# One plain column chunk of the output projection turned into a seven-product one, in a fused encoder layer on one core

## The chip, the cores and the metric

The kernel runs on one core of one Trainium2 chip. The metric is device time in microseconds (us) of the whole kernel; lower is better. Engines are named as in the profile: PE (TensorE), DVE (VectorE), ACT (ScalarE), POOL (GpSimd), SP (the queue that issues all loads and stores).

## The reference, cut to what matters

The layer normalizes x, runs four mixers, merges their outputs by sigmoid gates, projects the merged tensor with w_o (2048 by 2048), adds it to x, and runs a SwiGLU feed-forward block. The change lies in the projection with w_o:

```
merged = sum over branches b of sigmoid(h @ w_gate[b] + b_gate[b]) * y_b      # 512 x 2048
x = x + rms_norm(merged @ w_o, norm_mix_post)
```

Everything is float32. The kernel gets near that precision from float16 products: each weight and each activation is split into a high and a low half, and high*high + high*low + low*high are added up.

## The kernel before, in words

Activations lie transposed: 128 channels on the partitions, 512 positions along the row. A weight matrix is worked through in column chunks of 256 columns. One chunk is four stage loads of 512 KB (quarters of the chunk: two halves of the contraction by two halves of the columns), which SP issues in program order into eight slots of `stage`; a slot is loaded again when the DVE has made the low half of what was in it (`FREED`).

A weight **unit** is 128x1024 values. `hi(u)` on ACT (line 631) writes its high half into a ring of four `wq` slots, `lo(u)` on DVE (line 1119) its low half, and PE then multiplies with it. Each engine works strictly in the order in which its program is written; they meet by semaphores (`hi_ready`, `lo_ready`, `unit_done`, `sums_made`, `t_made`, `t_hi`, `t_lo`).

There are two kinds of chunk:

- A **plain chunk** has 4 units. `plain_tile` issues 24 matmuls of 512 columns for each unit (lines 1978 to 1980), from the merged tiles as they are.
- A **Strassen chunk** has 7 units and forms the same 256 columns from seven half-wide products of 24 matmuls of 256 columns each (`strassen`, lines 1985 to 1987). For it the DVE makes four sums of weight quarters (`make_s3`, `make_s2`, `make_s1`, `make_s4`; lines 1136, 1142, 1147, 1152), ACT copies three products out of PSUM (`keep_product`, line 824), and the DVE adds them up (`c22_c21`, `c12_c11`). Four of the seven products read sums of the activations, `tset`, and three read the activations themselves.

The sums of the merged activations (`tset`, 8 pairs of tiles) are made pair by pair: `m_sums(i)` is five DVE instructions (line 1557 and lines 1167 to 1173), `t_high_merged(i)` one of ACT (line 852), `m_t_low(i)` one of DVE (line 1177). Pairs 0 to 2 are summed while the gates are still computed; pair 7 is complete only when the last merged tile is. So `m_sums(3)` to `m_sums(7)` and all eight `m_t_low` stand on the DVE behind the gates, beside the projection's first chunks.

The projection has 8 chunks. The first `PLAIN_O` = 2 are plain, and the other six are Strassen chunks, each with the same order of products; before the first of these PE waits for the whole `tset` (line 2294: `pe.wait_ge(t_lo, 2 * KP)`). The DVE's order beside the plain chunks is written out by hand (lines 1602 to 1627), as is ACT's (lines 854 to 892). After a plain tile ACT squares it (`norm_tile`, line 865), and POOL adds the squares up (line 604). SP also loads x again into `res` (line 416, two loads of 2 MB), ahead of chunk `PLAIN_O` of w_o and only after PE has finished the last gate branch (`unit_done` at `U_O`).

Of the kernel before, what the change touches and what calls it, by code (L numbers as in the profile page):

```python
# [14 lines left out]
P = 128  # L15
# [4 lines left out]
KP = KT // 2  # L20
# [43 lines left out]
UW = KP * P  # L64
# [4 lines left out]
PAIRS = KT // 2  # L69
C_D, C_B, C_AV, C_AU, C_C = 0, 4, 7, 9, 11  # L70
BRANCHES = (3, 1, 0, 2)
PLAIN_O, PLAIN_FFN = 2, 4
PIECES = (8, 7, 7)
PIECE_AT = (0, 8, 15)
NX = len(PIECES) * PAIRS
# [34 lines left out]
def strassen_units(cs, width=UW, order=range(7)):  # L110
    u, q = len(UNIT_AT), len(FREED)
    UNIT_AT.extend([(q, q + 2, q + 2, q, q + 1, q + 3, q + 3)[i] for i in order])
    UNIT_SUMS.extend([(0, 0, 4 * cs + 2, 4 * cs + 3, 4 * cs + 1, 0, 4 * cs + 4)[i] for i in order])
    UNIT_W.extend((width,) * SU)
    FREED.extend((u + 4, u + 5, u + 7, u + 7))


for _ in range(N_IN):
# [9 lines left out]
for c in range(PLAIN_O, PAIRS):  # L128
    if c >= PAIRS - 4:
        plain_units((UW,))  # L130
    assert len(UNIT_AT) == O_UNIT[c]
    strassen_units(CS_O + c - PLAIN_O)
assert len(UNIT_AT) == U_F
for _ in range(PLAIN_FFN - 1):
    plain_units((UW,) * 4)
# [62 lines left out]
def block_program(nc, x, w_in, w_gate, w_branch, w_c, w_o, w_ffn_in, w_ffn_out, vecs_d, rows_d, ws_d,  # L198
                  out, x2_spill, t_spill, y_spill):
    with ExitStack() as ctx:  # L200
# [414 lines left out]
        def _(act):  # L615
            def hi(u):

                q = UNIT_AT[u]
                if UNIT_SUMS[u]:
                    act.wait_ge(sums_made, UNIT_SUMS[u])  # L620
                else:
                    act.wait_ge(landed[SLOT[q]], LANDS[q])
                if u in E_UNIT:
                    dst = wq_e[:, E_UNIT.index(u), 0, 0:UNIT_W[u]]
                elif 4 <= u < 8:
                    dst = wq_t[:, u - 4, 0, 0:UNIT_W[u]]
                else:
                    dst = wq[:, WSLOT[u], 0, 0:UNIT_W[u]]
                    if u >= RING:
                        act.wait_ge(unit_done, DONE[WPREV[u]])  # L630
                nc.scalar.activation(dst, stage[:, SLOT[q], 0:UNIT_W[u]], ACT.Copy, scale=WSCALE).then_inc(hi_ready, 1)  # L631
# [187 lines left out]
            def keep_product(u, cs, i):  # L819

                act.wait_ge(unit_done, DONE[u])
                if cs >= 1:
                    act.wait_ge(c_read, 3 * (cs - 1) + (3, 3, 2)[i])
                nc.scalar.activation(copies[:, i, :], psum[:, Q1, 0:HS], ACT.Copy).then_inc(copied, 1)  # L824
# [34 lines left out]
            def norm_tile(u, dst, gain, j, sums):  # L859

                t = j % 2
                act.wait_ge(unit_done, DONE[u])
                if t == 0 and sums > 0:
                    act.wait_ge(osq_used, 2 * sums)
                nc.scalar.activation(squares[:, t, :], psum[:, t, :], ACT.Square, scale=UNSCALE).then_inc(osq_ready, 1)
                nc.scalar.activation(dst[:, j, :], psum[:, t, :], ACT.Copy,
                                     scale=vecs[:, gain + j:gain + j + 1]).then_inc(evicted1 if t else evicted0, 1)
# [9 lines left out]
            t_high_merged(5)  # L877
            hi(u + 6)
            t_high_merged(6)
            hi(u + 7)  # L880
            norm_tile(u + 3, mix, V_POST, 1, 0)
            t_high_merged(7)
            hi(u + 8)
            hi(u + 9)
            norm_tile(u + 5, mix, V_POST, 2, 1)
            hi(u + 10)
            act.wait_ge(osq_used, 2 * PLAIN_O - 1)
            keep_product(O_UNIT[PLAIN_O], CS_O, 1)
            hi(u + 11)
            norm_tile(u + 7, mix, V_POST, 3, 1)  # L890
            act.wait_ge(m_lo, KT)
            act.wait_ge(t_lo, 2 * KP)

# [9 lines left out]
            def o_chunk(c):  # L903
                u, cs = O_UNIT[c], CS_O + c - PLAIN_O
                v = O_UNIT[c + 1] if c + 1 < PAIRS else U_F
                if c > PLAIN_O:
                    keep_product(u, cs, 1)
                    hi(u + 3)
                    mixed(c - 1, cs - 1, 0)
                hi(u + 4)  # L910
                hi(u + 5)
                keep_product(u + 2, cs, 0)
                hi(u + 6)
                if v - 1 in E_UNIT:
                    hi(v - 1)
                hi(v)
                if c == PLAIN_O:
                    act.wait_ge(osq_used, 2 * PLAIN_O)
                keep_product(u + 4, cs, 2)
                hi(v + 1)  # L920
                hi(v + 2)
                mixed(c, cs, 1)
# [182 lines left out]
        def _(dve):  # L1105
# [3 lines left out]
            def lo(u):  # L1109

                q, w = UNIT_AT[u], UNIT_W[u]
                if u in E_UNIT:
                    slot = wq_e[:, E_UNIT.index(u)]
                elif 4 <= u < 8:
                    slot = wq_t[:, u - 4]
                else:
                    slot = wq[:, WSLOT[u]]
                dve.wait_ge(hi_ready, u + 1)
                V.scalar_tensor_tensor(out=slot[:, 1, 0:w], in0=stage[:, SLOT[q], 0:w], scalar=WSCALE,  # L1119
                                       in1=slot[:, 0, 0:w], op0=ALU.mult, op1=ALU.subtract).then_inc(lo_ready, 1)  # L1120
# [11 lines left out]
            def make_s3(u, cs):  # L1132
                a, c, d, b = quarters(u)
                for q in (UNIT_AT[u], UNIT_AT[u] + 1):
                    dve.wait_ge(landed[SLOT[q]], LANDS[q])
                V.tensor_tensor(c, a, c, ALU.subtract).then_inc(sums_made, 1)

            def make_s2(u, cs):
                a, c, d, b = quarters(u)
                dve.wait_ge(lo_ready, u + 2)  # L1140
                dve.wait_ge(sums_made, 4 * cs + 1)
                V.tensor_tensor(d, d, c, ALU.subtract).then_inc(sums_made, 1)  # L1142

# [7 lines left out]
                dve.wait_ge(lo_ready, u + 6)  # L1151
                V.tensor_tensor(b, b, d, ALU.subtract).then_inc(sums_made, 1)

            def c22_c21(u, cs):
                dve.wait_ge(unit_done, DONE[u + 3])
                dve.wait_ge(copied, 3 * cs + 3)
                V.tensor_tensor(cb[:, 1, 0:HS], psum[:, Q3, 0:HS], copies[:, 2, :], ALU.add).then_inc(c_read, 1)  # L1157
                V.tensor_tensor(cb[:, 1, HS:S], psum[:, Q2, 0:HS], copies[:, 2, :], ALU.add).then_inc(c_read, 1)
# [392 lines left out]
            def m_sums(i):  # L1551

                t = t_m[i % 3]
                dve.wait_ge(m_lo, 2 * i + 2)
                if i >= 3:
                    dve.wait_ge(t_lo, KP + i - 2)
                V.tensor_tensor(t.rearrange("p (h r) s -> p h r s", h=2), merged[:, :, :, i, 0, :], merged[:, :, :, i, 1, :],
                                ALU.add).then_inc(dve_step, 1)
                dve.wait_ge(dve_step, step.up())
                sum_halves(t)  # L1560

            def m_t_low(i):
                t_low(i, t_m[i % 3], KP + i + 1)
# [41 lines left out]
            m_t_low(1)  # L1605
            m_sums(4)
            m_t_low(2)
            lo(U_O + 4)
            m_sums(5)
            m_t_low(3)  # L1610
            lo(U_O + 5)
            m_sums(6)
            m_t_low(4)
            lo(U_O + 6)
            m_sums(7)
            m_t_low(5)
            lo(U_O + 7)
            u = O_UNIT[PLAIN_O]
            make_s3(u, CS_O)
            m_t_low(6)  # L1620
            lo(u)
            m_t_low(7)
            lo(u + 1)
            make_s2(u, CS_O)
            make_s1(u, CS_O)
            lo(u + 2)
            lo(u + 3)

            def o_chunk(c):
                u, cs = O_UNIT[c], CS_O + c - PLAIN_O  # L1630
                v = O_UNIT[c + 1] if c + 1 < PAIRS else U_F
                following = (v, cs + 1) if c + 1 < PAIRS else None
                lo(u + 4)
                lo(u + 5)
                make_s4(u, cs)
                if following:
                    make_s3(*following)
                lo(u + 6)
                if v - 1 in E_UNIT:
                    lo(v - 1)  # L1640
                lo(v)
                if c > PLAIN_O:
                    dve.wait_ge(evicted0, E_O + c)
                    dve.wait_ge(evicted1, E_O + c)
                c22_c21(u, cs)
                lo(v + 1)
                if following:
                    make_s2(*following)
                    make_s1(*following)
                lo(v + 2)  # L1650
                c12_c11(u, cs)
                lo(v + 3)
# [317 lines left out]
        def _(pe):  # L1970
# [238 lines left out]
            def strassen(s, u, cs, first=False, units=0, chunks=0, turn=None):  # L2209
# [23 lines left out]
                pe.wait_ge(c_read, at(3 * cs + 1, 3 * chunks, turn))  # L2233
                product(u + 6, Q3, lambda i: s[:, 0, 1, i], False)

            pe.wait_ge(consts_ready, 4)
            pe.wait_ge(ident_ready, 1)
            keep_clock(14)
# [46 lines left out]
            for c in range(PLAIN_O):  # L2285
# [5 lines left out]
                    plain_tile(u, 0, merged, wq)  # L2291
                pe.wait_ge(evicted1, E_O + c)
                plain_tile(u + 2, 1, merged, wq)
            pe.wait_ge(t_lo, 2 * KP)
            for c in range(PLAIN_O, PAIRS):
                strassen(merged, O_UNIT[c], CS_O + c - PLAIN_O)
            keep_clock(8)
            gathered_with_last()
# [193 lines left out]
```

## Time and profile before

| what | value |
|---|---|
| time, median of 3 runs | 2451.66 us (2450.83 to 2452.64) |
| the profiled execution, its own time | 2452.05 us |
| its span, first to last instruction | 2450.2 us |
| PE busy | 2430.8 us, 99% of the span |
| DVE busy | 2127.4 us, 87% |
| ACT busy | 1174.6 us, 48% |
| granted TensorE clock, mean | 0.998 |

The profiled execution is 1.85 us longer than its span, and 0.39 us above the median. "Busy" of PE includes the modelled end of each matmul; how fast it works is read from the starts of two matmuls that follow each other. In the rows, a bracket at the end of a line says how long the engine sat idle before it and what ended that.

### The profile page before, as it was taken

To read this page: it belongs to the slowest core of one execution; us is meant where nothing else is said; L and a number is where in the kernel's file an instruction comes from. 1 tells how busy PE (TensorE), PEld (TensorE's weight loads), DVE (VectorE), ACT (ScalarE), POOL (GpSimd) and SP (SyncE) were. 2 spreads that over 40 slices of the span, in tenths; PEclk is the share of its full clock that TensorE was granted. 3 is DMA by queue.
4 is the path that set the end of the run, shared out by engine and by line. 5 is a ranking of instruction groups with operands and counts; after the bars stand their busy time and mean duration, and the time that the engine had idled before them with its cause. 6 is when DMAs were issued, how large, how long until landed. Compare 5 with 4: busy or idle time off the path is not lost.

```text
span 2450.2 us, 45714 instructions
## 1 busy us (share of the span) xinstructions
PE 2430.8 (99%) x19390; PEld 1897.1 (77%) x19390; DVE 2127.4 (87%) x2296; ACT 1174.6 (48%) x1408; POOL 118.5 (5%) x93
## 2 busy tenths in 40 slices
PE   9999999999999999999999999999999999999998
PEld 4444445888888888858648888888888888888887
DVE  7998788788888888798898999999999998777776
ACT  5235334444444444456564555555555554444443
POOL 1000020000000000012310000000000000000011
PEclk9999999999999999999999999999999999999999
DMA  6221223233323323343343333333333346433436
GB/s 260 103 104 69 96 79 104 100 119 114 117 104 116 120 99 122 116 168 138 106 145 112 128 126 132 130 125 131 131 126 129 132 156 252 142 119 121 132 117 250
DMA packets 97208, 317.91 MB, mean 130 GB/s; under 512 B 9504, under 2 KB 26272, under 8 KB 95648
## 3 DMA queue, kind: packets, MB, share of 16 engines
q1 hardware_dynamic: 97056, 315.81, 37.4%
q8 instruction: 105, 1.72, 0.3%
q14 instruction: 47, 0.39, 0.1%
HBM read 292.18 MB, written 23.59 MB: 129 GB/s over the span
## 4 chain that ended last, share of the span: by engine, by line
PE 82%; DVE 13%; issue 3%; ACT 1%; DMA 1%; POOL 0%; DVEq 0%; SPq 0%; ACTq 0%; POOLq 0%
PE psum L1985 16%; PE psum L1987 16%; PE psum L1986 16%; PE psum L1978 5%; PE psum L1979 5%; PE psum L1980 5%; PE psum L2323 5%; PE psum L2324 5%; PE psum L2325 5%; DVE region_f L1359 3%; DVE wq L1119 2%; ACT wq L631 1%; DVE region_f L1678 1%; DVE region_t L1126 1%; DVE stage L1142 0%
## 5 line engine op out<-in xcount | busy, mean ns | idle before, releaser
L1119 DVE SCALAR_TENSOR_TENSOR wq<-stage,wq 128x1024 f16<-128x1024 f32 (+1 forms) x758 | 902.4, 1200 | 232.2 <-ACT wq L631 227.5
L631 ACT ACTIVATE wq<-stage 128x1024 f16<-128x1024 f32 (+1 forms) x758 | 776.6, 1030 | 678.3 <-DVE stage L1142 276.9
L1987 PE MATMUL psum<-region_t,wq 128*128 128x256 f16 x2368 | 645.5, 273 | 0.0
L1986 PE MATMUL psum<-region_t,wq 128*128 128x256 f16 x2368 | 645.5, 273 | 0.0
L1985 PE MATMUL psum<-region_t,wq 128*128 128x256 f16 x2368 | 645.5, 273 | 0.0
L1985 PE MATMUL psum<-region_f,wq 128*128 128x256 f16 x1776 | 484.1, 273 | 1.7 <-DVE work L1157 1.5
L1987 PE MATMUL psum<-region_f,wq 128*128 128x256 f16 x1776 | 484.1, 273 | 0.0
L1986 PE MATMUL psum<-region_f,wq 128*128 128x256 f16 x1776 | 484.1, 273 | 0.0
L1978 PE MATMUL psum<-region_f,wq 128*128 128x512 f16 x720 | 273.4, 380 | 1.2 <-DVE wq L1119 1.2
L1980 PE MATMUL psum<-region_f,wq 128*128 128x512 f16 x720 | 273.2, 379 | 0.0
L1979 PE MATMUL psum<-region_f,wq 128*128 128x512 f16 x720 | 273.2, 379 | 0.0
L1987 PEld LDWEIGHTS psum<-region_t,wq 128*128 128x128 f16 x2368 | 231.7, 98 | 26.8
L1985 PEld LDWEIGHTS psum<-region_t,wq 128*128 128x128 f16 x2368 | 231.7, 98 | 26.8
L1986 PEld LDWEIGHTS psum<-region_t,wq 128*128 128x128 f16 x2368 | 231.7, 98 | 26.8
L2323 PE MATMUL psum<-region_f,wq 128*128 128x256 f16 x873 | 238.0, 273 | 1.3 <-DVE wq L1119 1.3
L2324 PE MATMUL psum<-region_f,wq 128*128 128x256 f16 x873 | 238.0, 273 | 0.0
L2325 PE MATMUL psum<-region_f,wq 128*128 128x256 f16 x873 | 238.0, 273 | 0.0
L824 ACT ACTIVATE work<-psum 128x256 f32<-128x256 f32 x222 | 84.9, 382 | 291.4 <-PE psum L1987 253.9
L1985 PEld LDWEIGHTS psum<-region_f,wq 128*128 128x128 f16 x1776 | 173.8, 98 | 27.1 <-DVE wq L1119 3.2
L1986 PEld LDWEIGHTS psum<-region_f,wq 128*128 128x128 f16 x1776 | 173.8, 98 | 23.1
L1987 PEld LDWEIGHTS psum<-region_f,wq 128*128 128x128 f16 x1776 | 173.8, 98 | 20.1
L1980 PEld LDWEIGHTS psum<-region_f,wq 128*128 128x128 f16 x720 | 70.5, 98 | 85.2 <-issue 0.5
(265 smaller groups left out, 3011.3 us busy)
## 6 DMA issues: line engine op xcount, KB each, us to landing
stage<-w_ffn_in_chunks SPq DMA_DIRECT2D x176, 512.0 KB, 3.9
stage<-w_gate_chunks SPq DMA_DIRECT2D x128, 512.0 KB, 3.8
stage<-w_ffn_out_chunks SPq DMA_DIRECT2D x64, 448.0 KB, 3.7
stage<-w_in_chunks SPq DMA_DIRECT2D x52, 512.0 KB, 5.6
stage<-w_o_chunks SPq DMA_DIRECT2D x32, 512.0 KB, 4.3
stage<-w_ffn_out_chunks SPq DMA_DIRECT2D x32, 512.0 KB, 3.9
stage<-w_branch_chunks SPq DMA_DIRECT2D x24, 512.0 KB, 3.4
t_spill<-region_f SPq DMA_DIRECT2D x22, 512.0 KB, 3.2
```

The source lines that it names most:

```text
L631: nc.scalar.activation(dst, stage[:, SLOT[q], 0:UNIT_W[u]], ACT.Copy, scale=WSCALE).then_inc(hi_ready, 1)
L824: nc.scalar.activation(copies[:, i, :], psum[:, Q1, 0:HS], ACT.Copy).then_inc(copied, 1)
L1119: V.scalar_tensor_tensor(out=slot[:, 1, 0:w], in0=stage[:, SLOT[q], 0:w], scalar=WSCALE, in1=slot[:, 0, 0:w], op0=ALU.mult, op1=ALU.subtra ...
L1978: mm(to, w[:, 0, w_at:w_at + P], x_hi, start=start, stop=False)
L1979: mm(to, w[:, 0, w_at:w_at + P], x_lo, start=False, stop=False)
L1980: return mm(to, w[:, 1, w_at:w_at + P], x_hi, start=False, stop=stop)
L1985: mm(to, w[:, 0, w_at:w_at + P], x[:, 0, :], start=start, stop=False, skip_group_check=True)
L1986: mm(to, w[:, 0, w_at:w_at + P], x[:, 1, :], start=False, stop=False, skip_group_check=True)
L1987: return mm(to, w[:, 1, w_at:w_at + P], x[:, 0, :], start=False, stop=stop, skip_group_check=True)
L2323: mm(to, w[:, 0, i * P:i * P + P], xi[:, 0, :], start=first and i == 0, stop=False, skip_group_check=True)
L2324: mm(to, w[:, 0, i * P:i * P + P], xi[:, 1, :], start=False, stop=False, skip_group_check=True)
L2325: done = mm(to, w[:, 1, i * P:i * P + P], xi[:, 0, :], start=False, stop=last and i == n - 1, skip_group_check=True)
```

## The change

`PLAIN_O` becomes 1: the second chunk of w_o is no longer plain but a Strassen chunk. In this one chunk the seven products are taken in another order (`FIRST_O`): first the two that read merged tiles and unsummed weight quarters, then the one that reads `tset[3]`, for which PE awaits the sums of the activations pair by pair (`t_lo`), then the other three on sums, and last the third one on merged tiles. DVE and ACT get a new hand-written order for this stretch, and `FREED` follows the new order. As `PLAIN_O` is also the chunk ahead of which SP loads `res`, those two loads now stand ahead of the second chunk's four weight loads, where they stood ahead of the third's.

```diff
-PLAIN_O, PLAIN_FFN = 2, 4
+PLAIN_O, PLAIN_FFN = 1, 4
+FIRST_O = (0, 5, 1, 2, 3, 4, 6)
...
-    FREED.extend((u + 4, u + 5, u + 7, u + 7))
+    at = {i: u + n + 1 for n, i in enumerate(order)}
+    FREED.extend((at[3], at[4], max(at[2], at[6]), max(at[5], at[6])))
...
-    strassen_units(CS_O + c - PLAIN_O)
+    strassen_units(CS_O + c - PLAIN_O, UW, FIRST_O if c == PLAIN_O else range(7))
...
             t_high_merged(6)
-            hi(u + 7)
             norm_tile(u + 3, mix, V_POST, 1, 0)
             t_high_merged(7)
-            hi(u + 8)
-            hi(u + 9)
-            norm_tile(u + 5, mix, V_POST, 2, 1)
-            hi(u + 10)
             act.wait_ge(osq_used, 2 * PLAIN_O - 1)
             keep_product(O_UNIT[PLAIN_O], CS_O, 1)
-            hi(u + 11)
-            norm_tile(u + 7, mix, V_POST, 3, 1)
+            hi(u + 7)
+            hi(u + 8)
             act.wait_ge(m_lo, KT)
             act.wait_ge(t_lo, 2 * KP)
...
-                hi(u + 4)
-                hi(u + 5)
-                keep_product(u + 2, cs, 0)
+                    hi(u + 4)
+                    hi(u + 5)
+                    keep_product(u + 2, cs, 0)
+                else:
+                    hi(u + 5)
+                    keep_product(u + 3, cs, 0)
                 hi(u + 6)
...
-                keep_product(u + 4, cs, 2)
+                keep_product(u + (5 if c == PLAIN_O else 4), cs, 2)
...
-            def c22_c21(u, cs):
-                dve.wait_ge(unit_done, DONE[u + 3])
+            def c22_c21(u, cs, third=3):
+                dve.wait_ge(unit_done, DONE[u + third])
...
             m_t_low(2)
-            lo(U_O + 4)
             m_sums(5)
+            u = O_UNIT[PLAIN_O]
+            lo(u)
             m_t_low(3)
-            lo(U_O + 5)
             m_sums(6)
+            lo(u + 1)
             m_t_low(4)
-            lo(U_O + 6)
             m_sums(7)
+            lo(u + 2)
+            make_s3(u, CS_O)
             m_t_low(5)
-            lo(U_O + 7)
-            u = O_UNIT[PLAIN_O]
-            make_s3(u, CS_O)
+            make_s2(u, CS_O, 3)
             m_t_low(6)
-            lo(u)
             m_t_low(7)
-            lo(u + 1)
-            make_s2(u, CS_O)
+            lo(u + 3)
             make_s1(u, CS_O)
-            lo(u + 2)
-            lo(u + 3)
+            lo(u + 4)
...
+            def first_o_strassen():
+
+                u, cs = O_UNIT[PLAIN_O], CS_O
+                pe.wait_ge(lo_ready, u + 1)
+                pe.wait_ge(copied, 3 * cs)
+                product(u, Q1, lambda i: merged[:, 1, 0, i], True)
+                pe.wait_ge(lo_ready, u + 2)
+                pe.wait_ge(c_read, 3 * cs)
+                product(u + 1, Q4, lambda i: merged[:, 1, 1, i], True)
+                pe.wait_ge(lo_ready, u + 3)
+                for i in range(KP):
+                    pe.wait_ge(t_lo, KP + i + 1)
+                    last = three_half(Q2, wq[:, WSLOT[u + 2]], i * P, tset[:, 3, i], i == 0, i == KP - 1)
+                last.then_inc(unit_done, 1)
+                pe.wait_ge(lo_ready, u + 4)
+                pe.wait_ge(copied, 3 * cs + 1)
+                product(u + 3, Q1, lambda i: tset[:, 1, i], False)
+                pe.wait_ge(lo_ready, u + 5)
+                product(u + 4, Q3, lambda i: tset[:, 2, i], True)
+                pe.wait_ge(lo_ready, u + 6)
+                pe.wait_ge(copied, 3 * cs + 2)
+                product(u + 5, Q1, lambda i: tset[:, 0, i], False)
+                pe.wait_ge(lo_ready, u + 7)
+                pe.wait_ge(c_read, 3 * cs + 1)
+                product(u + 6, Q3, lambda i: merged[:, 0, 1, i], False)
...
-            pe.wait_ge(t_lo, 2 * KP)
-            for c in range(PLAIN_O, PAIRS):
+            first_o_strassen()
+            for c in range(PLAIN_O + 1, PAIRS):
                 strassen(merged, O_UNIT[c], CS_O + c - PLAIN_O)
```

## Rows read from the trace of the kernel before

**Rows 1.** The page: span, and busy time of the engines (share of span, instructions).

```profile
span 2450.2 us, 45714 instructions
PE 2430.8 (99%) x19390; PEld 1897.1 (77%) x19390; DVE 2127.4 (87%) x2296; ACT 1174.6 (48%) x1408; POOL 118.5 (5%) x93
```

**Rows 2.** Busy by stage: a DVE stretch, both plain chunks, the first Strassen chunk.

```profile
core 0: us, PE busy (x) PEld busy (x) DVE busy (x) ACT busy (x) POOL busy (x), PEclk, DMA share, GB/s
1047.67:1081.87 34.20, 33.98 (x156) 14.87 (x154) 33.31 (x41) 14.85 (x19) 6.32 (x4) 1.00 0.44 167
1039.70:1060.42 20.72, 20.72 (x98) 9.38 (x97) 18.74 (x25) 12.23 (x16) 1.92 (x2) 1.00 0.80 313
1060.42:1081.93 21.51, 21.23 (x98) 9.12 (x96) 21.13 (x25) 9.08 (x11) 4.40 (x3) 1.00 0.26 90
1081.93:1100.24 18.31, 18.31 (x168) 16.41 (x169) 17.33 (x16) 10.05 (x14) 1.76 (x1) 1.00 0.35 115
```

**Rows 3.** Timeline of PE, first matmul of the Strassen chunks: start, duration, what.

```profile
1081.93 0.28 PE L1985 MATMUL psum<-region_f,wq 128*128 128x256 f16 x1 [0.26 <-DVE region_t L1177]
```

**Rows 4.** Timeline of DVE beside the two plain chunks.

```profile
1047.67 1.22 DVE L1177 TENSOR_TENSOR region_t<-region_f,region_t 128x1024 f16<-128x1024 f32 x1
1048.99 1.23 DVE L1557 TENSOR_TENSOR region_f<-region_f 128x1024 f32<-128x1024 f16 x1
...
1051.97 1.22 DVE L1177 TENSOR_TENSOR region_t<-region_f,region_t 128x1024 f16<-128x1024 f32 x1
...
1056.28 1.22 DVE L1177 TENSOR_TENSOR region_t<-region_f,region_t 128x1024 f16<-128x1024 f32 x1
1057.41 1.22 DVE L1119 SCALAR_TENSOR_TENSOR wq<-stage,wq 128x1024 f16<-128x1024 f32 x1
1058.55 1.22 DVE L1557 TENSOR_TENSOR region_f<-region_f 128x1024 f32<-128x1024 f16 x1
1059.80 1.38 DVE L1167 TENSOR_TENSOR region_f<-region_f 128x256 f32<-128x256 f32 x1
...
1062.47 1.22 DVE L1177 TENSOR_TENSOR region_t<-region_f,region_t 128x1024 f16<-128x1024 f32 x1
...
1080.66 1.21 DVE L1177 TENSOR_TENSOR region_t<-region_f,region_t 128x1024 f16<-128x1024 f32 x1
```

**Rows 5.** Timeline of POOL in the same stretch.

```profile
1059.03 1.87 POOL L604 TENSOR_TENSOR std<-std,work 128x512 f32<-128x512 f32 x1 [10.69 <-ACT work L865]
```

**Rows 6.** Timeline of SP's issues from 1000 us (x8: eight loads merged).

```profile
1007.99 24.80 SPq L389 DMA_DIRECT2D stage<-w_o_chunks  x8
1039.89 1.17 SPq L416 DMA_DIRECT2D region_f<-x_t  x2
1041.10 35.51 SPq L389 DMA_DIRECT2D stage<-w_o_chunks  x8
```

**Rows 7.** Line 389, loads issued from 1043 to 1046 us, with time to landing.

```profile
L389 SPq DMA_DIRECT2D stage<-w_o_chunks x1: 328/328/328, 1043.0 to 1043.0; - x1
DMA to landing us min/median/max: 14.7/14.7/14.7
```

**Rows 8.** Timeline of ACT: a weight's high half, and a product's copy.

```profile
1084.30 1.06 ACT L631 ACTIVATE wq<-stage 128x1024 f16<-128x1024 f32 x1 [6.26 <-DVE stage L1142]
...
1090.00 0.38 ACT L824 ACTIVATE work<-psum 128x256 f32<-128x256 f32 x1 [0.43 <-PE psum L1987]
```

**Rows 9.** Timeline of DVE: one of the two adds of `c22_c21`.

```profile
1095.88 0.42 DVE L1157 TENSOR_TENSOR work<-psum,work 128x256 f32<-128x256 f32 x1
```

**Rows 10.** Busy by stage around the later norm, where PE waits (columns as in rows 2).

```profile
1205.00:1208.00 3.00, 2.37 (x12) 0.90 (x10) 3.00 (x3) 1.52 (x2) 2.21 (x2) 1.00 0.74 252
1211.00:1214.00 3.00, 1.03 (x6) 0.31 (x4) 2.90 (x4) 2.82 (x5) 0.85 (x1) 1.00 0.00 0
1214.00:1217.00 3.00, 3.00 (x9) 1.10 (x8) 2.90 (x3) 1.46 (x2) 2.84 (x3) 0.54 0.98 333
1217.00:1220.00 3.00, 3.00 (x14) 1.28 (x13) 3.00 (x2) 0.93 (x2) 2.92 (x2) 0.89 0.05 16
```

More of the change, by code:

```diff
@@ L1136, in make_s3, with make_s2 @@
                 V.tensor_tensor(c, a, c, ALU.subtract).then_inc(sums_made, 1)
-            def make_s2(u, cs):
+            def make_s2(u, cs, split=2):
                 a, c, d, b = quarters(u)
-                dve.wait_ge(lo_ready, u + 2)
+                dve.wait_ge(lo_ready, u + split)
                 dve.wait_ge(sums_made, 4 * cs + 1)
@@ L1632, in o_chunk @@
                 following = (v, cs + 1) if c + 1 < PAIRS else None
-                lo(u + 4)
+                if c > PLAIN_O:
+                    lo(u + 4)
                 lo(u + 5)
@@ L1644, in o_chunk @@
                     dve.wait_ge(evicted1, E_O + c)
-                c22_c21(u, cs)
+                c22_c21(u, cs, 3 if c > PLAIN_O else 4)
                 lo(v + 1)
```

## The prediction, made before the changed kernel was run

> **What bounds the kernel now.** I read the page first. PE is busy for 2430.8 of 2450.2 us [rows 1], so a saving of PE's work shows in the time, and so does every new wait of PE. Next came busy time by stage, with borders at the first matmuls of the chunks. A plain chunk takes 20.72 us and a Strassen chunk 18.31, for 168 matmuls, so 0.109 us each and 2.62 a product [rows 2]. Third, the waits around the Strassen chunks' start: PE's first Strassen matmul starts at 1081.93, after 0.26 us of waiting for a DVE instruction of line 1177, that is, for the last `m_t_low` [rows 3]. That row tells most. From 1047.67, where the DVE begins `m_t_low(0)`, to 1081.87, where `m_t_low(7)` ends, the DVE is busy for 33.31 of 34.20 us [rows 2, 4]. So two plain chunks, 41.4 us of PE work, are about what the DVE needs to get `tset` made. There is no slack in that cover.
>
> **What PE gains.** Seven half-wide products in place of four wide units: 20.72 - 18.31 = 2.41 us [rows 2]. The second plain chunk really took until 1081.93, 21.51 us [rows 2], so 0.79 us of small waits went with it, and 3.2 us is the most that the change can give. That is 0.13% of the time; I take 0.2% (4.9 us) as what a measurement of this kernel can tell from no change.
>
> **What the DVE has to do, and when it is done.** I build its new order from the pitches in rows 4. `m_t_low` followed by `m_sums`: 1.32 (1047.67 to 1048.99). One `m_sums`: 2.98 (1048.99 to 1051.97), but 3.92 (1058.55 to 1062.47) where a POOL add falls on it: POOL's add ran from 1059.03 for 1.87 us [rows 5], and the DVE's next small instruction took 1.38 us [rows 4]. Any other full-width instruction after another: 1.14 (1056.28 to 1057.41, 1057.41 to 1058.55).
>
> Up to `m_t_low(2)` at 1056.28 nothing changes. Then `m_sums(5)` at 1057.60; with one POOL add on it `lo(u)` starts at 1061.52 and its unit is ready at 1062.74. `m_t_low(3)` 1062.66, `m_sums(6)` 1063.98, `lo(u+1)` 1066.96, ready 1068.18. `m_t_low(4)` 1068.10, `m_sums(7)` 1069.42, with the second POOL add `lo(u+2)` 1073.34, ready 1074.56. Then at 1.14 each `make_s3`, `m_t_low(5)`, `make_s2`, `m_t_low(6)`, `m_t_low(7)` (1079.04, ended 1080.26), `lo(u+3)` (ready 1081.40) and `make_s1` (ended 1082.54). `hi(u+4)` needs that sum: 1.06 us on ACT [rows 8], 1083.64, then `lo(u+4)`, ready about 1084.90.
>
> So `m_t_low(7)` ends only 1.6 us earlier than now: one instruction fewer stands ahead of it, and one POOL add fewer falls on it.
>
> **What PE then does.** The first plain chunk ends at 1060.42 [rows 2]. Product 1 waits 2.3 us for `lo(u)` and runs from 1062.75 to 1065.37. Product 2 waits 2.8 us, from 1068.2 to 1070.8. Product 3 waits 3.8 us for `lo(u+2)`, and then pair by pair for `tset`; its last pair comes at 1080.26, so it ends at 1080.6. That awaiting by pairs only lets its first pairs run early. Product 4 waits for `lo(u+3)`: 1081.45 to 1084.07. Product 5 waits for `lo(u+4)`: 1084.95 to 1087.57. Product 6 follows at once and ends at 1090.19. Before product 7 there is a new wait. Product 7 accumulates in the bank that `c22_c21` must have read, and `c22_c21` needs the copy of product 6, which now stands right ahead of it. Copy 0.38 us [rows 8], add 0.42 [rows 9], and the 0.17 us that the last matmul lasts beyond its pitch, with handovers 1.1 us. Queued behind that DVE add is only the next chunk's work, which has 2.6 us to spare. Product 7 runs from 1091.3 to 1093.9.
>
> The third chunk starts at 1081.93 now and at 1093.9 then: 12.0 us later. Nothing behind gives that back, since PE is busy without a gap there (18.31 of 18.31 us [rows 2]). The waits together are 15.2 us; less the 3.2 us gained, that is the 12.0. Bounds: without any POOL lock on the two `m_sums` 1.9 us less, so 10.1; the floor, `tset` done at 1080.26 less those 1.9 and four products and a third of a microsecond behind it, without another wait, is a loss of 7.3.
>
> **Loads.** SP issues the two `res` loads at 1039.89, and only then, from 1041.10, the loads behind them, of which the one issued at 1043.0 took 14.7 us to land, to 1057.7 [rows 6, 7]. The second chunk's loads were issued before that, among the eight from 1007.99 on; now they take the places behind the 4 MB. `hi(u)` must be done by 1061.5 and `hi(u+1)`, which takes the fourth quarter, by 1067.0. With 1.06 us for each [rows 8] that leaves at least 2.7 us and some 8 us. I take nothing; upwards, a landing that takes twice as long (1043 + 29.4 = 1072.4) would hold `lo(u+1)` 6.5 us. The third chunk's loads come behind and are wanted after 1087. The shifted ring slots and the later `FREED` touch only loads wanted a chunk later; POOL's and ACT's work is off the path: nothing.
>
> **The clock.** PE now stands idle for 2.3, 2.8 and 3.8 us. Around the later norm a stretch of 3 us with 1.97 us idle was followed by one with a granted clock of 0.54 and one of 0.89, while a stretch with 0.63 idle kept 1.00 [rows 10]; the lower of the two levels is 1.2 GHz, half of 2.4. One such fall costs (0.46 + 0.11) x 3 = 1.7 us of PE time. Up to product 3 it hides behind the DVE. From product 4 on it counts, less the 0.9 us that product 4 has to spare: between 0 and 1.7 for one fall. I take 0.8.
>
> The Trainium skill (TensorE: Matmul & The Clock Gate, "HAM oscillation — how this bites in real kernels") says that where matmul bursts are parted by waits, each burst can start at the halved clock again, so it speaks against this change. The rows agree for the one long wait and not for the short ones; by that rule the time would be that of the second rival below.
>
> **The rivals.**
>
> First, the sums come in time: the DVE stretch shortens so far that PE's first products cover it, and the kernel comes out up to 3.2 us better, 2449 us, within 0.2%. For it speaks that two products no longer need `tset`, 5.2 us of cover. It decides where `m_t_low(7)` ends by about 1068, when product 3 would end; it must do so 12 us earlier than worked out, and of 34.20 us only 0.9 were idle. 5%, with 1% for more than 0.2% better.
>
> Second, PE works at half clock from product 4 to product 7: four products of 5.24 us instead of 2.62, 10.5 us more less the 0.9 spare, 2474 us. For it speak the many waits, against it that from 1084.95 on PE has one wait of 1.1 us. 9%.
>
> Third, the second chunk's loads land late behind `res`: 6.5 us more, 2471 us; against it the landing of the same place in the queue [rows 7]. 4%.
>
> Fourth, a smaller loss because waits overlap better than I laid them out, down to the floor of 7.3: 2459 us. 5%.
>
> **How the numbers follow.** The profiled execution took 2452.05 us, its span of 2450.2 and 1.85 around it, and is 0.39 above the median. 2452.05 + 12.0 + 0.8 = 2464.9; against the median 2464.5. The forecast itself has 77% and reaches from 10.1 without the clock (2461.8) to two falls of the clock and a microsecond of handovers (2468). For 8 in 10 the range takes in most of the fourth rival and the near part of the second and third: 2459.5 to 2470. Faster by over 0.2%: 1%; within it: the rest of the first rival, 4%; slower: 95%.
>
> **What the profile would show.** PE waiting at lines 1985 to 1987 for `wq` (line 1119) three times before 1075, and in the third product for line 1177; `m_t_low(7)` ending near 1080; ACT's copy and the DVE's line 1157 releasing the seventh product; the next chunk starting near 1094; granted clock under 1 between 1060 and 1085; PE without gaps behind. The prediction is wrong if the DVE has finished `tset` much before 1078, if ACT waits for a landing beyond 1061, or if the clock stays down after 1085.

## The result, and the profile after

The changed kernel takes 2465.23 us (median of 5 runs, 2464.60 to 2465.85), the kernel before 2451.66 us: 13.6 us more, a ratio of 1.0055 with a 95% interval of 1.0043 to 1.0067. The prediction was 2464.5 us.

The page of the changed kernel, answering to [rows 1]:

```profile
span 2462.8 us, 45889 instructions
PE 2432.8 (99%) x19462; PEld 1904.9 (77%) x19462; DVE 2135.8 (87%) x2306; ACT 1179.2 (48%) x1414; POOL 117.4 (5%) x93
```

The profiled execution took 2464.6 us, 12.55 more than that of before; its span is 12.6 longer. Where that lies shows in the busy time by stage, with the borders of [rows 2] (the DVE's stretch, the plain chunk, the chunk that was changed, the next chunk):

```profile
core 0: us, PE busy (x) PEld busy (x) DVE busy (x) ACT busy (x) POOL busy (x), PEclk, DMA share, GB/s
1048.01:1080.61 32.60, 25.01 (x129) 13.94 (x127) 31.40 (x40) 12.52 (x16) 3.47 (x3) 0.84 0.43 177
1040.05:1060.77 20.72, 20.72 (x97) 9.30 (x95) 18.57 (x26) 12.45 (x16) 1.25 (x2) 1.00 0.95 383
1060.77:1094.68 33.91, 24.80 (x170) 18.41 (x170) 31.71 (x34) 12.23 (x15) 2.22 (x2) 0.80 0.22 76
1094.68:1112.99 18.31, 18.31 (x170) 16.43 (x168) 15.81 (x16) 11.39 (x16) 3.50 (x2) 1.00 0.36 116
```

The plain chunk and the chunk behind are what they were. The changed chunk takes 33.91 us where the second plain chunk took 21.51 [rows 2]: 12.4 us more, all of the difference but 0.2. In it the DVE is busy for 31.71 us and PE for 24.80, of which a part runs at a lower clock. The DVE's stretch from the first `m_t_low` to the last is 32.60 us where it was 34.20: it is 1.6 us shorter, as worked out, but it now ends 20 us after the only plain chunk, where it used to end together with the second one.

The timeline of PE in that chunk, the matmuls that waited:

```profile
1063.25 0.28 PE L1983 MATMUL psum<-region_f,wq 128*128 128x256 f16 x1 [2.33 <-DVE wq L1119]
...
1068.68 0.28 PE L1983 MATMUL psum<-region_f,wq 128*128 128x256 f16 x1 [0.98 <-DVE wq L1119]
...
1075.00 0.40 PE L1983 MATMUL psum<-region_t,wq 128*128 128x256 f16 x1 [3.52 <-DVE wq L1119]
...
1079.54 0.40 PE L1983 MATMUL psum<-region_t,wq 128*128 128x256 f16 x1 [0.52 <-DVE region_t L1177]
...
1080.67 0.40 PE L1983 MATMUL psum<-region_t,wq 128*128 128x256 f16 x1 [0.31 <-DVE region_t L1177]
...
1081.81 0.39 PE L1983 MATMUL psum<-region_t,wq 128*128 128x256 f16 x1 [0.31 <-DVE wq L1119]
...
1092.06 0.27 PE L1983 MATMUL psum<-region_f,wq 128*128 128x256 f16 x1 [1.14 <-DVE work L1157]
```

Each wait names its cause: products 1, 2, 3 and 4 wait for a weight's low half (line 1119), the last pairs of product 3 for `m_t_low` (line 1177), product 7 for the add of `c22_c21` (line 1157). Read the starts, not the brackets, for how long a product takes: at full clock product 1 would have ended 2.62 us after 1063.25, and product 2 began 5.4 us after it, but only the last 0.98 us were idle, since product 1 ran at a granted clock of 0.59 (below). Idle time and slow matmuls together, the wait for `lo(u+1)` is the 2.8 us that were forecast.

The DVE, at the places that PE waited for:

```profile
1057.94 1.23 DVE L1557 TENSOR_TENSOR region_f<-region_f 128x1024 f32<-128x1024 f16 x1
...
1060.11 1.48 DVE L1171 TENSOR_TENSOR region_f<-region_f 128x256 f32<-128x256 f32 x1
...
1061.97 1.22 DVE L1119 SCALAR_TENSOR_TENSOR wq<-stage,wq 128x1024 f16<-128x1024 f32 x1
...
1067.41 1.22 DVE L1119 SCALAR_TENSOR_TENSOR wq<-stage,wq 128x1024 f16<-128x1024 f32 x1
...
1069.87 2.10 DVE L1557 TENSOR_TENSOR region_f<-region_f 128x1024 f32<-128x1024 f16 x1
...
1073.72 1.22 DVE L1119 SCALAR_TENSOR_TENSOR wq<-stage,wq 128x1024 f16<-128x1024 f32 x1
...
1078.26 2.35 DVE L1177 TENSOR_TENSOR region_t<-region_f,region_t 128x1024 f16<-128x1024 f32 x2
1080.54 1.22 DVE L1119 SCALAR_TENSOR_TENSOR wq<-stage,wq 128x1024 f16<-128x1024 f32 x1
1081.67 1.22 DVE L1147 TENSOR_TENSOR stage<-stage 128x1024 f32<-128x1024 f32 x1
1084.01 2.36 DVE L1119 SCALAR_TENSOR_TENSOR wq<-stage,wq 128x1024 f16<-128x1024 f32 x2 [1.12 <-ACT wq L633]
```

This execution entered the stretch 0.34 us later than that of before (1048.01 to 1047.67 at the first `m_t_low`). With that taken off, `lo(u)`, `lo(u+1)` and `lo(u+2)` start at 1061.63, 1067.07 and 1073.38, where 1061.52, 1066.96 and 1073.34 were forecast, and the last `m_t_low` ends at 1080.27 (1078.26 + 2.35 = 1080.61), forecast 1080.26. The instructions of 1.48 and 2.10 us are the ones on which POOL's two adds fell (first and second line below). ACT's high halves `hi(u)` and `hi(u+1)` waited for their loads, and had them at 1054.52 and 1058.36:

```profile
1060.05 1.27 POOL L606 TENSOR_TENSOR std<-std,work 128x512 f32<-128x512 f32 x1 [11.36 <-ACT work L867]
1069.21 1.68 POOL L606 TENSOR_TENSOR std<-std,work 128x512 f32<-128x512 f32 x1 [7.90 <-ACT work L867]
...
1054.52 1.06 ACT L633 ACTIVATE wq<-stage 128x1024 f16<-128x1024 f32 x1 [1.03 <-DMA stage<-w_o_chunks]
...
1058.36 1.06 ACT L633 ACTIVATE wq<-stage 128x1024 f16<-128x1024 f32 x1 [0.57 <-DMA stage<-w_o_chunks]
```

### The profile page after: what moved, and what is told of

Same layout as the page of the kernel before. It is cut to its first block, busy times and chain, and to the rows that moved or that the text cites. A ratio compares the mean times of both kernels' runs of the same rounds, so it can differ in the third digit from the quotient of the medians.

```text
span 2462.8 us, 45889 instructions
## 1 busy us (share of the span) xinstructions
PE 2432.8 (99%) x19462; PEld 1904.9 (77%) x19462; DVE 2135.8 (87%) x2306; ACT 1179.2 (48%) x1414; POOL 117.4 (5%) x93
## 4 chain that ended last, share of the span: by engine, by line
PE 84%; DVE 12%; issue 2%; ACT 1%; DMA 1%; POOL 0%; DVEq 0%; SPq 0%; ACTq 0%; POOLq 0%
PE psum L1983 17%; PE psum L1984 17%; PE psum L1985 17%; PE psum L1976 5%; PE psum L1978 5%; PE psum L1977 5%; PE psum L2347 5%; PE psum L2348 5%; PE psum L2349 5%; DVE region_f L1359 3%; DVE wq L1119 2%; DVE region_f L1676 1%; DVE region_t L1126 1%; ACT wq L633 1%; DVE wq L1126 0%
## 5 line engine op out<-in xcount | busy, mean ns | idle before, releaser
L1983 PE MATMUL psum<-region_t,wq 128*128 128x256 f16 x2400 | 655.9, 273 | 4.7 <-DVE wq L1119 3.8
L1984 PE MATMUL psum<-region_t,wq 128*128 128x256 f16 x2400 | 655.9, 273 | 0.0
L1985 PE MATMUL psum<-region_t,wq 128*128 128x256 f16 x2400 | 655.8, 273 | 0.0
L1983 PE MATMUL psum<-region_f,wq 128*128 128x256 f16 x1800 | 491.5, 273 | 5.9 <-DVE wq L1119 3.3
L1985 PE MATMUL psum<-region_f,wq 128*128 128x256 f16 x1800 | 491.4, 273 | 0.0
L1984 PE MATMUL psum<-region_f,wq 128*128 128x256 f16 x1800 | 491.4, 273 | 0.0
L1976 PE MATMUL psum<-region_f,wq 128*128 128x512 f16 x688 | 261.3, 380 | 1.8 <-DVE wq L1119 1.8
L1983 PEld LDWEIGHTS psum<-region_t,wq 128*128 128x128 f16 x2400 | 235.3, 98 | 33.9 <-DVE wq L1119 4.6
L1977 PE MATMUL psum<-region_f,wq 128*128 128x512 f16 x688 | 261.3, 380 | 0.0
L1978 PE MATMUL psum<-region_f,wq 128*128 128x512 f16 x688 | 261.1, 380 | 0.0
L1985 PEld LDWEIGHTS psum<-region_t,wq 128*128 128x128 f16 x2400 | 235.5, 98 | 27.8
L1984 PEld LDWEIGHTS psum<-region_t,wq 128*128 128x128 f16 x2400 | 235.3, 98 | 27.5
L2347 PE MATMUL psum<-region_f,wq 128*128 128x256 f16 x873 | 238.0, 273 | 1.1 <-DVE wq L1119 1.1
L2348 PE MATMUL psum<-region_f,wq 128*128 128x256 f16 x873 | 238.0, 273 | 0.0
L2349 PE MATMUL psum<-region_f,wq 128*128 128x256 f16 x873 | 238.0, 273 | 0.0
```

Source lines behind the costliest of these rows:

```text
L1976: mm(to, w[:, 0, w_at:w_at + P], x_hi, start=start, stop=False)
L1977: mm(to, w[:, 0, w_at:w_at + P], x_lo, start=False, stop=False)
L1978: return mm(to, w[:, 1, w_at:w_at + P], x_hi, start=False, stop=stop)
L1983: mm(to, w[:, 0, w_at:w_at + P], x[:, 0, :], start=start, stop=False, skip_group_check=True)
L1984: mm(to, w[:, 0, w_at:w_at + P], x[:, 1, :], start=False, stop=False, skip_group_check=True)
L1985: return mm(to, w[:, 1, w_at:w_at + P], x[:, 0, :], start=False, stop=stop, skip_group_check=True)
```

## The experiments

Eight kernels ran, each beside the kernel before, which had a median of 2452.40 us in the first four and 2452.32 in the last four. The changed kernel's 2465.23 stands beside 2451.66, from an earlier set; the kernel before moved by 0.7 us between the sets, so a difference from 2465.23 is uncertain by about that much, and where it matters the traces decide. The theory: the DVE, which works its instructions in order, sets when PE may go on. Against it stood the loads behind `res`, the clock, and the new order of products itself.

**The loads back in their old place** (`e1_res_later`):

```diff
-                if c == PLAIN_O:
+                if c == 2:
                     sp.wait_ge(unit_done, U_O)
```

> The changed kernel with one part undone: the two res loads stand again ahead of the third chunk's loads, so the second chunk's four loads go out early, as they did before the change. My theory (the DVE's chain of activation sums and low halves sets when PE may go on): ACT's two waits for loads (1.03 and 0.57 us) vanish, and the time stays within 1 us of the changed kernel's 2465.2, so 2464.2 to 2466.2. Rival (the loads behind res hold up the second chunk): 1.6 us or more less, 2463.6 or below.

Measured 2464.44 us (2463.13 to 2465.08). In the changed kernel the view of ACT's waits had this line, and in this run it is gone:

```profile
ACT wq L633 <- DMA stage<-w_o_chunks: 1.6, 2, 1.0
```

PE's first waits are unmoved:

```profile
1062.70 0.28 PE L1983 MATMUL psum<-region_f,wq 128*128 128x256 f16 x1 [2.21 <-DVE wq L1119]
...
1068.14 0.28 PE L1983 MATMUL psum<-region_f,wq 128*128 128x256 f16 x1 [0.98 <-DVE wq L1119]
```

They come 0.55 us earlier than in the changed kernel's trace, but the first `m_t_low` of this run starts at 1047.58, 0.43 earlier already. ACT's 1.6 us of waiting for loads was off the path. The median is 0.8 us under the changed kernel's, inside the 1 us that was allowed. Against the kernel before of its own set it is 12.0 us more, where the changed kernel was 13.6 more, so the times alone would not rule out the rival's 1.6. The traces do: product 7 starts 44.1 us after the first `m_t_low` in both (1047.58 to 1091.72 here, 1048.01 to 1092.06 there). The loads are not the cause.

**A shorter DVE chain, by work left out** (`e2_narrow_low`):

```diff
             def m_t_low(i):
-                t_low(i, t_m[i % 3], KP + i + 1)
+                dve.wait_ge(t_hi, KP + i + 1)
+                V.tensor_tensor(tset[:, :, i, 1, 0:32], t_m[i % 3][:, :, 0:32], tset[:, :, i, 0, 0:32], ALU.subtract).then_inc(t_lo, 1)
```

> The changed kernel with the low halves of the merged activations' sums computed for an eighth of their columns only (this part of the computation is left out), so each of the eight instructions m_t_low shrinks from 1.14 us to about 0.35, the pitch of the small instructions of the sums. My theory: the DVE's chain is 8 x 0.8 = 6.3 us shorter, PE's fifth product starts that much earlier, and the time is 2458.9 (2457.5 to 2460.5). Rivals (the copy ahead of the seventh product, the clock, or the loads set the loss): 2464 to 2466, no change.

Measured 2458.29 us (2457.49 to 2459.52), 6.9 under the changed kernel. The eight instructions lost most of their length, and PE, whose program is the same, went on that much sooner. In this run product 4 starts at 1074.81 where it started at 1081.81, and product 7 at 1084.85, still behind its own wait. Counted from the first `m_t_low` (1047.70 here), product 7 comes 6.9 us sooner than in the changed kernel:

```profile
1074.81 0.28 PE L1984 MATMUL psum<-region_t,wq 128*128 128x256 f16 x1 [1.32 <-DVE wq L1119]
...
1084.85 0.27 PE L1984 MATMUL psum<-region_f,wq 128*128 128x256 f16 x1 [1.14 <-DVE work L1157]
```

**The usual order of products** (`e3_usual_order`; the DVE's and ACT's order follows it):

```diff
-FIRST_O = (0, 5, 1, 2, 3, 4, 6)
...
-            first_o_strassen()
-            for c in range(PLAIN_O + 1, PAIRS):
+            pe.wait_ge(t_lo, 2 * KP)
+            for c in range(PLAIN_O, PAIRS):
                 strassen(merged, O_UNIT[c], CS_O + c - PLAIN_O)
```

> The changed kernel with the special order of the seven products undone: the second chunk is a Strassen chunk like the others, and PE awaits all activation sums ahead of its first product. My theory: the sums are ready about 1.1 us earlier (one low half fewer stands ahead of them), near 1079.5, and only then all seven products follow, 18.3 us, so the third chunk starts near 1098 where it started at 1094.7: 3.1 us more, and up to 1.7 more for a halved clock at the start: 2468.3 to 2470. Rival (the new order and its 1.1 us wait ahead of the seventh product cost more than they bring): 2465 or less.

Measured 2468.92 us (2468.36 to 2470.95), 3.7 over the changed kernel. The view of PE's waits from 1055 to 1100 has one row:

```profile
PE psum L1976 <- DVE region_t L1172: 18.5, 1, 18.5
```

So the special order does what its edit says: it puts PE's work into that wait. By the medians it recovers 3.7 us of it, but not all of that is the order's own. Behind the wait of 18.5 us the first 16 matmuls of this run stand 0.21 us apart instead of 0.11 (start to start), which is 1.6 us, and the granted clock there is 0.50:

```profile
1079.00:1082.00 3.00, 2.84 (x14) 2.03 (x15) 2.37 (x3) 0.00 (x0) 0.00 (x0) 0.50 0.00 0
```

What PE needs after its first two products, `lo(u+2)` and the last pairs, is late in both.

**Three sums moved into the gates** (`e4_early_sums`). `m_sums(3)` to `m_sums(5)` are made in gates 6 and 7, each into a buffer in tiles of `c_out` and `d_out` that no branch needs any more; `res`, which lands there, is loaded once they are used up. The DVE's and ACT's order behind the gates is written anew to fit (not shown):

```diff
-               for i in (E, E + 2 * S, E + 4 * S)]
+               for i in (E, E + 2 * S, E + 4 * S, O + 2 * b2, O + 3 * b2, O + 3 * b2 + 2 * S, E, E + 2 * S)]
...
                 if j == 1 and 3 <= jj < 6:
                     m_sums(jj - 3)
+                if (jj, j) in ((6, 1), (7, 1), (7, 2)):
+                    m_sums({(6, 1): 3, (7, 1): 4, (7, 2): 5}[jj, j])
...
-                if c == PLAIN_O:
+                if c == 3:
                     sp.wait_ge(unit_done, U_O)
+                    sp.wait_ge(t_lo, KP + 6)
```

> The changed kernel with three of the five m_sums that stand behind the gates moved forward into the gates, where the DVE has idle time, each with a buffer of its own in tiles that no branch needs any more; res is loaded later because it lands there. My theory: the chain behind the gates is 3 x 3.16 = 9.5 us shorter, and the time 2455.7 (2454 to 2458). Rival (it is not the length of that chain): 2464 to 2466. Rival within my theory (the DVE has no room in the gates): PE waits in the gates and the gain is under 5 us, 2460 or more.

Measured 2454.71 us (2453.97 to 2455.59): 10.5 under the changed kernel, 2.3 over the kernel before (ratio 1.001, interval 1.0001 to 1.0020). All the work is done, in another place. PE's waits from 1055 to 1100 shrink to these, and the gates show none that they didn't have (1.4 us at line 1984 from 300 to 1041 us, against 1.5 before):

```profile
PE psum L1984 <- DVE wq L1121: 3.1, 3, 1.8
PE psum L1984 <- DVE work L1159: 1.1, 1, 1.1
PE psum L1984 <- DVE region_t L1179: 0.6, 1, 0.6
```

**The same with two plain chunks** (`e5_two_plain_early`, the kernel before with the edit above):

> The kernel before (two plain chunks) with the same three m_sums moved forward into the gates. My theory: with two plain chunks the chain of activation sums was just covered, PE waited 0.26 us for it, so taking 9.5 us off it brings at most 0.6 us: between 0.6 less and 0.4 more than the kernel before, the same. Rival (the early sums make the kernel shorter by themselves, whatever the number of plain chunks): 5 us or more less than the kernel before.

Measured 2451.09 us (2450.06 to 2451.53), a ratio of 0.9995 with an interval of 0.9986 to 1.0004. PE waits nowhere from 1055 to 1100. The median is 1.2 us under the kernel before, where at most 0.6 was expected, but the interval doesn't tell it from no change. By the trace it is 0.8 us: the third chunk starts here, where it started at 1081.93:

```profile
1081.09 0.27 PE L1986 MATMUL psum<-region_f,wq 128*128 128x256 f16 x1
```

Early sums bring some 10 us with one plain chunk and next to nothing with two: there the second plain chunk already covers the chain.

**Four of the five sums early, and the seventh product in a bank of its own** (`e6_all_early_own_bank`). A bank is a part of PSUM in which a product is added up. Beside the edits of `e4_early_sums` and `e8_own_bank`, `m_sums(6)` goes into the last gate, and the DVE's order behind the gates is this:

```diff
+            m_t_low(0)
+            m_t_low(1)
+            m_sums(7)
+            m_t_low(2)
+            m_t_low(3)
+            m_t_low(4)
+            u = O_UNIT[PLAIN_O]
+            lo(u)
+            m_t_low(5)
+            make_s3(u, CS_O)
+            lo(u + 1)
+            m_t_low(6)
+            lo(u + 2)
+            make_s2(u, CS_O, 3)
+            m_t_low(7)
+            make_s1(u, CS_O)
+            lo(u + 3)
+            lo(u + 4)
```

> The changed kernel with four of the five m_sums moved into the gates, the DVE's order behind them written anew, and the seventh product accumulated in a bank of its own, so that PE need not wait for the copy ahead of it. My theory: the DVE is then done with the sums by about 1069, PE waits some 1.5 us in all, and the third chunk starts near 1080.0, 1.9 us ahead of the kernel before: 1.9 us less than it (0.5 to 2.4 less). Rival (something else in the one plain chunk costs time): 2 us or more above the kernel before.

Measured 2450.80 us (2449.90 to 2451.29), 1.5 under the kernel before, a ratio of 0.9995 (0.9986 to 1.0004). One wait of PE is left from 1000 us to the end of the projection:

```profile
1069.99 0.28 PE L1988 MATMUL psum<-region_t,wq 128*128 128x256 f16 x1 [1.65 <-DVE wq L1121]
```

From there four products follow without a gap, so the third chunk starts at 1069.99 + 4 x 2.62 = 1080.5, 1.4 us ahead of before. That fits the 1.5 us, but the timing by itself doesn't resolve it. Nor is all of it due to the changed chunk: `e5_two_plain_early`, with two plain chunks, starts its third chunk at 1081.09 (the first `m_t_low` is within 0.05 us in the two). Against that, the Strassen chunk brings 0.6 us by the traces and 0.3 by the medians; the wait of 1.65 us takes most of the 2.4 that it saves on PE.

**The waits filled with matmuls** (`e7_filled_waits`):

```diff
+                def fill(n):
+                    w = merged[:, 1, 0, 0]
+                    for _ in range(n):
+                        mm(psum[:, 7, 0:HS], w[:, 0, 0:P], w[:, 0, :], start=True, stop=True, skip_group_check=True)
+
+                fill(18)
                 pe.wait_ge(lo_ready, u + 1)
...
+                fill(22)
                 pe.wait_ge(lo_ready, u + 2)
...
+                fill(30)
                 pe.wait_ge(lo_ready, u + 3)
```

> The changed kernel with 18, 22 and 30 extra matmuls of 256 columns (their results are not used) in PE's three long waits, to keep the clock up. My theory: the DVE sets the times up to the fifth product, and the halved clock cost 0.2 us at most behind it: the same as the changed kernel within 1 us, 2464.2 to 2466.2, with a granted clock near 1 up to 1075. Rival (the clock is a large part of the loss): 2 us or more less, 2463 or below.

Measured 2464.82 us (2464.26 to 2464.90): the same. Granted clock in the changed kernel, by stage (columns as in rows 2):

```profile
1063.00:1066.00 3.00, 2.75 (x15) 2.04 (x16) 2.86 (x4) 1.09 (x2) 0.00 (x0) 0.59 0.00 0
...
1069.00:1072.00 3.00, 2.48 (x23) 1.97 (x21) 2.86 (x2) 0.65 (x2) 1.68 (x1) 1.00 0.02 5
...
1075.00:1078.00 3.00, 3.00 (x15) 2.14 (x16) 3.00 (x3) 0.17 (x1) 0.00 (x0) 0.50 0.00 0
1078.00:1081.00 3.00, 2.17 (x10) 0.97 (x9) 3.00 (x4) 1.06 (x1) 0.00 (x0) 0.50 0.00 0
1081.00:1084.00 3.00, 2.69 (x14) 1.58 (x13) 1.89 (x2) 1.08 (x2) 0.00 (x0) 0.50 0.00 0
1084.00:1087.00 3.00, 3.00 (x29) 2.67 (x28) 2.96 (x3) 1.31 (x2) 0.00 (x0) 0.99 0.24 60
...
1090.00:1093.00 3.00, 1.86 (x18) 1.46 (x16) 2.51 (x4) 1.33 (x2) 0.00 (x0) 1.00 0.67 187
```

and with the waits filled:

```profile
1063.00:1066.00 3.00, 3.00 (x30) 2.70 (x28) 2.76 (x6) 0.02 (x1) 0.00 (x0) 1.00 0.02 5
...
1075.00:1078.00 3.00, 1.24 (x10) 0.62 (x8) 3.00 (x4) 0.69 (x1) 0.00 (x0) 1.00 0.00 0
1078.00:1081.00 3.00, 1.26 (x9) 0.67 (x10) 3.00 (x4) 0.37 (x1) 0.00 (x0) 1.00 0.00 0
1081.00:1084.00 3.00, 3.00 (x17) 2.14 (x15) 1.88 (x2) 2.00 (x2) 0.00 (x0) 0.50 0.02 5
```

The first matmuls of products 4 and 7 in this run:

```profile
1080.74 0.28 PE L1983 MATMUL psum<-region_t,wq 128*128 128x256 f16 x1 [0.63 <-DVE wq L1119]
...
1091.58 0.27 PE L1983 MATMUL psum<-region_f,wq 128*128 128x256 f16 x1 [1.14 <-DVE work L1157]
```

The clock stays full up to 1081 and PE is hardly further on: product 4 starts 33.7 us after the first `m_t_low` (1047.05 here), in the changed kernel 33.8. It isn't PE's own pace that holds it there. The fill doesn't keep the clock up for product 4 (0.50 from 1081 to 1084): ahead of it lie the waits inside product 3, which were not filled. What a full clock at that place would bring, this run doesn't show; `e2_narrow_low` does (below, under the clock).

**The seventh product in a bank of its own** (`e8_own_bank`):

```diff
-                pe.wait_ge(c_read, 3 * cs + 1)
-                product(u + 6, Q3, lambda i: merged[:, 0, 1, i], False)
+                pe.wait_ge(evicted0, E_O + 1)
+                product(u + 6, 0, lambda i: merged[:, 0, 1, i], True)
...
                 dve.wait_ge(unit_done, DONE[u + 6])
+                if cs == CS_O:
+                    V.tensor_tensor(copies[:, 0, :], copies[:, 0, :], psum[:, 0, 0:HS], ALU.add).then_inc(dve_step, 1)
+                    dve.wait_ge(dve_step, step.up())
```

> The changed kernel with the seventh product accumulated in a bank of its own and added by one more DVE instruction, so that PE needn't wait for the copy of the sixth. My theory: the wait of 1.14 us ahead of the seventh product goes and nothing takes its place, 1.1 us less: 2464.1 (2463.3 to 2465). Rival (the DVE is late there anyway, so the wait moves to the next chunk): no change, 2465.2.

Measured 2464.59 us (2463.63 to 2465.77), 0.6 under the changed kernel, within its scatter. The trace tells more: the seventh product starts without a wait at 1090.71, where in `e1_res_later`, whose first `m_t_low` began within 0.02 us of this run's, it starts at 1091.72 (second line).

```profile
1090.71 0.27 PE L1986 MATMUL psum<-region_f,wq 128*128 128x256 f16 x1
...
1091.72 0.27 PE L1983 MATMUL psum<-region_f,wq 128*128 128x256 f16 x1 [1.14 <-DVE work L1157]
```

So the copy costs 1.0 us of the 13.6. Nothing takes the wait's place: product 7 and the next chunk's first product follow each other without a gap.

## Why the prediction was right

**The cover was gone.** That is the step on which the sign rested: two plain chunks were about as long as the DVE needs for `tset`. `e5_two_plain_early` and `e4_early_sums` show it from both sides: the same 9.5 us off the chain are worth 10.5 us with one plain chunk and 1.2 (0.8 by the trace), inside the noise, with two. `e2_narrow_low` shows it is the DVE's time and not the order: shorter instructions in the same places, 6.9 us less.

**The DVE's order, built from pitches.** Forecast and trace agree within 0.2 us at all the places shown above. The POOL adds fell where forecast, and cost about what the row of before had shown.

**PE's waits.** 15.2 us in all were forecast for the chunk; 33.91 - 18.31 = 15.6 were lost to waits and clock. The wait ahead of product 7 was put at 1.1 us and is 1.14. The third chunk started 12.4 us later than before (1094.68 - 0.34 against 1081.93), with 12.0 forecast without the clock and 12.8 with it.

**The clock** was put at 0.8 us, between 0 and 1.7. It fell, and stayed at half through product 3 and the first 11 of product 4's 24 matmuls. Up to 1081.81 that cost nothing, since PE still had to wait for `lo(u+3)` there. The 11 matmuls ran at a pitch (start to start) of 0.21 us where 0.11 is the full one, which costs 1.1 us. But `lo(u+4)`, which product 5 needs, was ready only at 1085.23 (the first of the two low halves from 1084.01), some 0.8 us after product 4 would have ended at full clock, so little of it counted. `e2_narrow_low` measures how much: there, with the clock at 1.00 throughout, product 7 starts 10.04 us after product 4, in the changed kernel 10.25. So the clock cost 0.2 us, and the term of 0.8 was 0.6 too large. (In `e7_filled_waits` it is 10.84: there the clock cost 0.8.) The second rival, half clock from product 4 to 7, did not come: 0.99 from 1084 to 1087.

By the rule of the Trainium skill (TensorE: Matmul & The Clock Gate, "HAM oscillation — how this bites in real kernels") each burst behind a wait could start slow. The trace agrees for the bursts behind 2.33 us of idle time (0.59, slow from its fourth matmul on) and 3.52 us (0.50), and not for those behind 0.98 us (product 2, 1.00 from 1069 to 1072) and 1.14 us (product 7, 1.00 from 1090 to 1093). In `e2_narrow_low`, with waits of 2.66, 1.32 and 0.69 us, no stage from 1063 to 1087 shows less than 1.00; the one behind the start of product 4 is this:

```profile
1075.00:1078.00 3.00, 2.60 (x24) 2.08 (x22) 1.88 (x2) 2.08 (x3) 0.00 (x0) 1.00 0.00 0
```

**The other rivals.** The sums didn't come in time. The loads came at 1054.5 and 1058.4 by ACT's waits, well ahead of 1061.5 and 1067.0, so the third rival's condition was not met, and `e1_res_later` shows that even the waits seen cost nothing. The smaller loss did not come, since the waits did not overlap better than laid out.

What is left: 13.6 us by the medians, 12.55 by the two profiled executions. The other runs of the changed kernel lie up to 1.25 us above the profiled one; where they spend that was not profiled. `e1_res_later` and `e7_filled_waits`, which leave the DVE's chain as it is, were 12.0 and 12.5 us over the kernel before beside them, so the larger figure did not come back.

**Luck.** The step that was forecast, the third chunk's start, came within 0.4 us. That the median came within 0.7 us owes something to luck: the clock's term was 0.6 us too large, and the medians lie 1.0 us further apart than the profiled executions, and the two pull opposite ways.

## What to carry to other kernels

A slower form of the work on the critical engine can be the cover that another engine's preparation needs: before replacing it, lay the other engine's instructions end to end from the trace and see when the first thing needed is ready. A new order on the waiting engine only fills the gap with what is ready (3.7 us here, 1.6 of it by the clock). The loss goes where the late engine's work is moved to a stage in which it has room (10.5 us here). And a saving of 2.4 us on PE, for which four sums of some 3 us each had to be moved first, came to about 0.6 us at the end against two plain chunks with early sums, which the timing didn't tell from nothing.

## What the runs showed of the hardware

Filling PE's waits with matmuls kept the granted clock at 1.00 from 1063 to 1081, and it still fell to 0.50 right after, in the stage behind 6 us with PE busy for 1.24 and 1.26 of 3 us and no idle time longer than 1.77 us. So the clock of a stage can't be read from that stage's own work: product 4 ran slow from 1081 to 1084 in both kernels, with different stages in front of it. Nor do PE's waits in the stretch settle it: in `e1_res_later` and `e8_own_bank` products 1 to 4 start within 0.02 us of each other, and from 1063 to 1066 the one was granted 0.58 (first line), the other 1.00:

```profile
1063.00:1066.00 3.00, 3.00 (x18) 2.23 (x17) 2.83 (x4) 0.54 (x1) 0.00 (x0) 0.58 0.00 0
...
1063.00:1066.00 3.00, 2.48 (x23) 1.98 (x21) 2.83 (x4) 0.53 (x1) 0.00 (x0) 1.00 0.00 0
```

In `e4_early_sums` both POOL adds fell on two `m_t_low` in a row, which took 4.50 us together where a pair without an add takes 2.35:

```profile
1059.15 4.50 DVE L1179 TENSOR_TENSOR region_t<-region_f,region_t 128x1024 f16<-128x1024 f32 x2
```
